# A three-branch mixer layer on 8 cores: bf16 weight pieces, feature-major GLA, convolution taps from PSUM, SiLU gates, DMA transposes, and tiles interleaved

## The chip, the cores and the metric

The kernel runs on the 8 cores of one Trainium2 chip. Each core takes one of the 8 batch entries and runs the same program; nothing is exchanged between cores. The metric is the device time of the slowest core in microseconds (us).

## The reference

Per batch entry, with x of 4096 positions x 1024 features, float32:

```python
h = rms_norm(x, norm_g)
proj = h @ w_in                                   # 1024 -> 4624
u_lru, q, k, v, g_lr, q_xa, gate = split(proj)    # 1024, 256, 256, 512, 16, 512, 2048
u = causal_depthwise_conv(u_lru, conv_w, conv_b)  # width 4
r, i = sigmoid(u @ w_a + b_a), sigmoid(u @ w_i + b_i)          # 8 heads of 128
log_a = -8 * r * softplus(-lam)
y_lru = scan(a=exp(log_a), b=sqrt(1 - exp(2 * log_a)) * (i * u))   # h_t = a_t h_{t-1} + b_t
log_alpha = log_sigmoid(g_lr @ w_g2 + b_g) / 16
cum = cumsum of log_alpha inside chunks of 64
q_dec, k_dec = q / 8 * exp(cum), k * exp(-cum)    # 4 heads, keys 64, values 128
o = tril(q_dec @ k_dec.T) @ v + q_dec @ state     # state: decayed per chunk, plus k.T @ v
y_gla = rms_norm_per_head(o) * gla_norm_g
y_xa = softmax(q_xa @ km.T / sqrt(128)) @ vm      # 256 memory tokens, 4 heads of 128
y = concat(y_lru, y_gla, y_xa) * silu(gate)       # 2048
out = rms_norm(x + y @ w_out, final_norm_g)
```

## The kernel before

The 4096 positions are cut into 16 tiles of 256 (`T`), a tile into two halves of 128 (`j`) and four chunks of 64. Five programs are written out by hand, one per engine; each engine runs its list in order, and counters (semaphores) tie them together. So the order in the lists, and not a scheduler, decides what waits behind what.

*Setup.* SP loads the float32 weights through two staging buffers (`STG`); DVE and ACT convert them to bf16 and multiply the norm gains into them (L552, L556, L561, L757 to L766). Only when weights and memory keys and values are done does the first tile begin.

*A tile.* ACT squares and sums x (L429), POOL makes 1/sqrt (L849, L851), ACT scales x to bf16 (L436), TensorE transposes the 1024 features (`tr`, L317) and ACT copies them from PSUM (L441). From this feature-major tile `HT` TensorE computes the gate blocks (`gate`), the LRU inputs (`lru_u`) and memory queries (`xq`) as 256-column matmuls (L212), and values and q/k position-major as 512-column matmuls (`tok`, L233).

*LRU.* For each of 8 feature chunks ACT copies the projection (L460), POOL does the four taps (L831, L834, L836) and a bf16 copy (L841), TensorE the two gate products (L239, L240), ACT tanh and exponentials (L470 to L476) and, four chunks at a time, the root as logarithm and exponential (L481, L484), DVE the products (L651, L657) and the recurrence (L665), POOL the product with the gate (L859).

*GLA.* `gla_g` takes the decay logits to the position-major form and makes the running sums with float32 matmuls against triangular matrices, then transposes:

```python
e.matmul(out=PB[b][:, 0:256], lhsT=GLR[:, j * 128:(j + 1) * 128], rhs=WG[:, :], start=True, stop=True).then_inc(full[b], 1)
b = begin(("cum", t, j), MM)
e.wait_ge(a_gla, NSUB * t + j + 1)
e.matmul(out=PB[b][:, 0:256], lhsT=CST[:, C_L:C_L + 128], rhs=GLA[:, :], start=True, stop=True)
e.matmul(out=PB[b][:, 256:512], lhsT=CST[:, C_U:C_U + 128], rhs=GLA[:, :], start=True, stop=True).then_inc(full[b], 1)
...
b = begin(("tq", t, j), TB)
e.wait_ge(d_kd, NSUB * t + j + 1)
```

These are L261, then L264 and L265 behind ACT's exponential and logarithm, then the transposes (L274) behind three ACT exponentials and DVE's products.

Each step waits for the one ahead of it on another engine, and TensorE's list has nothing between them. `gla_o` adds the masked and the state part in one bank and makes the state's update; DVE carries the state chunk by chunk (L698, L703). `ones` (L311) sums squares for the head norm, after an ACT square (L536) that stands directly ahead of it.

*Memory attention.* Scores stand with memory tokens on partitions, so the softmax sum is a matmul with ones (L255), DVE divides 128x256 elements (L726), and there is no subtraction of a maximum.

*Gates.* ACT takes tanh(gate/2) (L453), DVE makes (1 + tanh) * gate (L644).

*Output.* `out(t - 1)` runs as one block of 64 matmuls of 512 columns in the middle of tile t (L328); DVE adds the residual (L737), ACT squares, POOL makes 1/sqrt, DVE scales (L740), SP stores.

The matmul groups rotate through small rings of PSUM banks (`TOK` 2, `MM` 4, `OB` 1, `TB` 1).

Of the kernel before, what the change touches and what calls it, by code (L numbers as in the profile page):

```python
# [9 lines left out]
ALU = mybir.AluOpType  # L10

D = 1024
# [3 lines left out]
INW = 4624  # L16
MIXW = 2048
EPS = 1e-6
O_LRU, O_Q, O_K, O_V, O_GLR, O_XQ, O_GATE = 0, 1024, 1280, 1536, 2048, 2064, 2576
NPV = 96  # L20
PV_CONVW, PV_CONVB, PV_BA, PV_BI, PV_LAM, PV_NG, PV_MNG, PV_GNG = 0, 32, 40, 48, 56, 64, 72, 80
C_ID, C_L, C_U, C_SEL, C_ONE, NCC = 0, 128, 256, 384, 386, 514
# [4 lines left out]
HALF = INW // 2  # L27
TOK, MM, OB, TB = (0, 1), (2, 3, 4, 5), (6,), (7,)


def build(S):
# [8 lines left out]
    win_d = dram("w_in", [D, INW])  # L40
    wkv_d = dram("w_mem_kv", [D, D])
    wout_d = dram("w_out", [MIXW, D])
    wa_d = dram("wa", [128, 8 * 128])
    wi_d = dram("wi", [128, 8 * 128])
    pv_d = dram("pvec", [128, NPV])
    wg2b_d = dram("wg2b", [17, 256])
    fgb_d = dram("fgb", [128, D])
# [3 lines left out]
    with contextlib.ExitStack() as es:  # L51
# [5 lines left out]

        W1 = sb("W1", [128, 8, INW], BF16)
        W2 = sb("W2", [128, 16, D], BF16)
        WA = sb("WA", [128, 8, 128], BF16)  # L60
        WI = sb("WI", [128, 8, 128], BF16)
        KT = sb("KT", [128, 4, MEM], BF16)
        VM = sb("VM", [128, 2, 512], BF16)
        FGB = sb("FGB", [128, D])
        CST = sb("CST", [128, NCC])
        IDB = sb("IDB", [128, 128], BF16)
        ONB = sb("ONB", [128, 128], BF16)
        PV = sb("PV", [128, NPV])
# [974 lines left out]
```

## Time and profile before

| | before |
|---|---|
| median of 3 runs | 1944.97 us (1942.6 to 2032.61) |
| profiled execution, its own time | 1943.26 us |
| its span on the slowest core | 1941.7 us |
| busy share of PE, DVE, ACT, POOL | 64%, 43%, 53%, 43% |
| mean granted TensorE clock, core 3 | 0.777 of full speed |
| HBM read, written | 68.03 MB, 16.78 MB |

The span is the time from the first to the last instruction of the slowest core; 1.6 us of the execution lie around it. Busy times are sums over the span; a group is named by its line, engine, operation and tiles. PE is TensorE's matmuls, PEld its weight loads.

### The profile page before, as it was taken

Reading aid. Unit: us, or ns where it says so; the run is one execution under the profiler, and the core shown is the slowest. Engines: PE = TensorE matmul, PEld = TensorE weight load, DVE = VectorE, ACT = ScalarE, POOL = GpSimd, SP = SyncE. Lnnn points to the kernel's source line nnn. Section 1 sums busy time; section 2 is a strip of 40 time slices with the busy share of each in tenths; the row PEclk is TensorE's granted clock in tenths of the full one; section 3 lists DMA queues with packets and bytes.
Section 4 is the critical chain, followed back from the end, with each engine's and each line's share of the span. In section 5 each row is a group of like instructions: output and inputs, shape, how many; then the busy total and the mean of one; then the engine's idle time right before and its main releaser. Section 6 shows DMA issues by size and latency. Waiting matters only on the chain.

```text
span 1941.7 us, 28512 instructions; the slowest of 8 cores (1936.1 to 1941.7 us)
## 1 busy us (share of the span) xinstructions
PE 1249.2 (64%) x7456; PEld 808.6 (42%) x7456; DVE 836.2 (43%) x1566; ACT 1027.2 (53%) x1906; POOL 839.6 (43%) x1740
## 2 busy tenths in 40 slices
PE   0027677676848676775867767685767677585774
PEld 0014444444535353443534444453545354353442
DVE  1211635435363534445253544535353453635354
ACT  1325755555475555556465555547555555646443
POOL 0004544534544544444544453453454444454442
PEclk9997777787867777786877777786777878787777
DMA  7940001010010101001010101001010100101010
GB/s 247 330 166 22 12 1 66 1 55 12 11 55 1 66 1 66 1 24 42 1 66 1 66 1 55 12 1 66 1 66 1 66 1 22 45 1 66 1 44 22
DMA packets 19327, 86.63 MB, mean 45 GB/s; under 512 B 2001, under 2 KB 2018, under 8 KB 18146
## 3 DMA queue, kind: packets, MB, share of 16 engines
q1 hardware_dynamic: 19170, 84.81, 12.5%
q8 instruction: 65, 1.06, 0.2%
q14 instruction: 92, 0.75, 0.1%
HBM read 68.03 MB, written 16.78 MB: 44 GB/s over the span
## 4 chain that ended last, share of the span: by engine, by line
PE 33%; ACT 27%; issue 18%; POOL 9%; DVE 7%; DMA 5%; ACTq 1%; DVEq 0%; POOLq 0%; SPq 0%
PE pb L212 11%; PE pb L233 7%; PE pb L328 4%; POOL lu L836 4%; ACT L470 4%; DMA stg<-w_in 3%; POOL LT L834 3%; ACT ltr L470 2%; ACT SG L453 2%; ACT L516 2%; ACT HT L441 2%; ACT lm L484 2%; ACT lm L476 2%; PE pb L264 2%; PE ptb L317 2%
## 5 line engine op out<-in xcount | busy, mean ns | idle before, releaser
L212 PE MATMUL pb<-HT,W 128*128 128x256 bf16 (+1 forms) x3712 | 574.1, 322 | 34.4 <-ACT HT L441 21.9
L212 PEld LDWEIGHTS pb<-HT,W 128*128 128x128 bf16 (+1 forms) x3712 | 423.1, 115 | 165.1 <-issue 46.7
L836 POOL TENSOR_TENSOR lu<-lu,LT 128x256 f32<-128x256 f32 x384 | 280.1, 729 | 58.0 <-POOL LT L834 1.4
L644 DVE SCALAR_TENSOR_TENSOR SG<-SG,pb 128x512 bf16<-128x512 bf16 x128 | 87.7, 685 | 342.8 <-ACT SG L453 342.7
L328 PE MATMUL pb<-W,YT 128*128 128x512 bf16 x1024 | 226.5, 382 | 8.4 <-POOL YT L866 8.4
L834 POOL TENSOR_SCALAR LT<-lu,PV 128x256 f32<-128x256 f32 x384 | 193.5, 504 | 44.1 <-POOL lu L836 44.1
L429 ACT ACTIVATE hb<-xl 128x1024 bf16<-128x1024 f32 x64 | 67.5, 1055 | 222.1 <-DVE xl L737 212.8
L651 DVE SCALAR_TENSOR_TENSOR liu<-lti,lu 128x256 bf16<-128x256 f32 x128 | 76.2, 595 | 244.3 <-ACT lti L471 242.9
L828 POOL COPY lu<-UH 128x3 f32<-128x3 f32 x128 | 23.8, 186 | 345.4 <-ACT lu L460 339.0
L328 PEld LDWEIGHTS pb<-W,YT 128*128 128x128 bf16 x1024 | 100.8, 99 | 128.4 <-issue 12.7
L856 POOL COPY HST<-lh 128x1 f32<-128x1 f32 x128 | 26.0, 203 | 281.8 <-DVE lh L665 281.8
L233 PE MATMUL pb<-W,HT 128*128 128x512 bf16 x512 | 144.1, 438 | 0.0
L665 DVE TENSOR_TENSOR_SCAN lh<-la,HST,lm 128x256 f32<-128x256 f32 x128 | 108.6, 849 | 31.5 <-DVE lm L657 20.6
L453 ACT ACTIVATE SG<-pb 128x512 bf16<-128x512 f32 x128 | 75.9, 593 | 87.1 <-PE pb L212 77.6
L726 DVE RECIPROCAL rd<-pb 128x256 f32<-128x256 f32 x64 | 111.7, 1746 | 5.6 <-PE pb L255 5.6
L253 PE MATMUL pb<-ex,VM 128*128 128x256 bf16 x128 | 34.9, 370 | 119.2 <-ACT ex L494 85.7
L239 PE MATMUL pb<-lub,WA 128*128 128x256 bf16 x128 | 45.5, 355 | 94.8 <-DVE SG L644 57.6
L311 PE MATMUL pb<-GSQ,ONB 128*128 128x512 bf16 x32 | 16.2, 505 | 127.8 <-ACT GSQ L536 127.8
L866 POOL TENSOR_TENSOR YT<-rd,SG 128x256 bf16<-128x256 f32 x64 | 43.1, 674 | 122.9 <-DVE rd L728 122.9
L698 DVE SCALAR_TENSOR_TENSOR S<-S,DEC,pb 64x128 f32<-64x128 f32 x256 | 88.3, 345 | 3.1 <-issue 0.2
L470 ACT ACT_TABLE_LOAD x64 | 82.1, 1283 | 13.9 <-PE pb L240 13.2
L740 DVE SCALAR_TENSOR_TENSOR xl<-xl,SS,FGB 128x1024 f32<-128x1024 f32 x32 | 41.1, 1284 | 111.3 <-POOL SS L851 111.3
(121 smaller groups left out, 2268.3 us busy)
## 6 DMA issues: line engine op xcount, KB each, us to landing
xl<-x SPq DMA_DIRECT2D x64, 512.0 KB, 4.8
stg<-w_in SPq DMA_DIRECT2D x8, 2312.0 KB, 12.1
out<-xl SPq DMA_DIRECT2D x32, 512.0 KB, 2.7
stg<-w_out SPq DMA_DIRECT2D x4, 2048.0 KB, 10.7
stg<-w_mem_kv SPq DMA_DIRECT2D x2, 2048.0 KB, 10.5
MX<-mem SPq DMA_DIRECT2D x2, 512.0 KB, 7.1
FGB<-fgb SPq DMA_DIRECT2D x1, 512.0 KB, 5.9
stg<-wa SPq DMA_DIRECT2D x1, 512.0 KB, 6.9
```

Of the source, the lines that this page charges most:

```text
L212: m = e.matmul(out=PB[b][0:width, off:off + T], lhsT=W1[:, dc, col:col + width], rhs=HT[:, dc, :], start=(dc == 0), stop=(dc == 7))
L233: m = e.matmul(out=PB[b][:, :], lhsT=HT[:, dc, j * 128:(j + 1) * 128], rhs=W1[:, dc, col:col + 512], start=(dc == 0), stop=(dc == 7))
L328: m = e.matmul(out=PB[b][:, :], lhsT=YT[:, fc, j * 128:(j + 1) * 128], rhs=W2[:, fc, nh * 512:(nh + 1) * 512], start=(fc == 0), stop=(fc = ...
L453: e.activation(out=SG[:, 2 * p:2 * p + 2, :], in_=PB[b][:, 0:2 * T].rearrange("p (c t) -> p c t", c=2), func=AF.Tanh, scale=0.5).then_inc( ...
L470: e.activation(out=Ltr[s][:, :], in_=PB[b][:, 0:T], func=AF.Tanh, scale=0.5, bias=dp(c)).then_inc(a_tr, 1)
L644: e.scalar_tensor_tensor(out=SG[:, 2 * p:2 * p + 2, :], in0=SG[:, 2 * p:2 * p + 2, :], scalar=1.0, in1=PB[b][:, 0:2 * T].rearrange("p (c t ...
L651: e.scalar_tensor_tensor(out=Liu[c % 4][:, :], in0=Lti[c % 2][:, :], scalar=1.0, in1=Lu[c % 2][:, :], op0=ALU.add, op1=ALU.mult).then_inc( ...
L665: e.tensor_tensor_scan(out=Lh[c % 2][:, :], data0=La[c % 4][:, :], data1=Lm[c % 4][:, :], initial=HST[:, c:c + 1], op0=ALU.mult, op1=ALU.a ...
L698: m = e.scalar_tensor_tensor(out=S32[psl, kc, :], in0=S32[psl, kc, :], scalar=DEC[psl, kc, k:k + 1], in1=PB[b][psl, kc * 256 + hh * 128:kc ...
L726: e.reciprocal(out=RD[h % 2][:, :], in_=PB[b][:, T:2 * T]).then_inc(d_rc, 1)
L834: e.tensor_scalar(out=LT[:, :], in0=lr[:, k:k + T], scalar1=pv(PV_CONVW + c * 4 + k), scalar2=0.0, op0=ALU.mult, op1=ALU.add).then_inc(p_c ...
L836: e.tensor_tensor(out=lu[:, :], in0=lu[:, :], in1=LT[:, :], op=ALU.add).then_inc(p_cs, 1)
```

## The change

It rewrites all five lists. The mathematics stays.

- *Weights.* The host lays `w_in` out in nine pieces of 512 columns (and a small one for the decay rank), `w_mem_kv` in two, `w_out` in four. POOL issues DMAs that write them to SBUF as bf16; staging and conversion on DVE and ACT go. The norm gains move into the scaling of x (`xn`, DVE), the GLA norm gain into 4 of 16 row blocks of `w_out` (`w2g`, DVE, once).
- *Start.* The weight DMAs stand in POOL's list between its other work, and tiles 0 and 1 and the memory keys and values are begun as pieces land.
- *Transposes.* From tile 2 on x goes to feature-major by a DMA transpose on SP's queue (`trx`, 128x1024, two a tile); likewise the decayed keys (`trk`, 128x512, one) and the softmax weights (`tp`, 128x1024, two). TensorE transposes only tiles 0 and 1 and the memory.
- *LRU.* Three positions of halo stand ahead of each tile's features (copied by POOL, `halo`), and `u` is a matmul of 259 columns, so that all four taps read one PSUM bank: tap 3 and the bias on ACT (`tap0`), three on DVE (`taps`). POOL keeps the bf16 copy, the product with the root (`bx`) and the product with the gate (`y`). The root works on pairs of chunks, 512 wide.
- *GLA.* Logits, decays, q and k stay feature-major. The running sum is a DVE scan over 512 elements with a mask that restarts it at each chunk (`cscan`). The decayed q is written into a zeroed tile (`QZ`), so that heads need no masks on the state.
- *Memory attention.* Scores stand with positions on partitions; DVE takes the row maximum (`mx`), ACT exponentiates and sums in one instruction (`pe_`), DVE divides the weights (`nrm`).
- *Gates.* ACT evaluates SiLU into the buffer that is then multiplied in place by the branches and fed to the output projection.
- *Order.* One loop step takes the back of tile t-1, the front of tile t and the output of t-2 (and the first quarter of the output of t-1); the output projection is four blocks of 16 matmuls that stand apart.

```diff
+            def u(t, c):
...
+                    m = e.matmul(out=PB[b][:, 0:T + 3], lhsT=W1[:, P_L + c // 4, dc, (c % 4) * 128:(c % 4 + 1) * 128], rhs=HT[t % 2][:, dc, HALO - 3:HALO + T], start=(dc == 0), stop=(dc == 7))
...
+            def tap0(t, c):
...
+                e.activation(out=LU[:, n % 4, :], in_=PB[b][:, 3:3 + T], func=AF.Identity, scale=pv(PV_CONVW + 4 * c + 3), bias=pv(PV_CONVB + c)).then_inc(a_tap0, 1)
...
+            def silu(t, p):
...
+                e.activation(out=sg[:, i:i + 2, :], in_=PB[b][:, :].rearrange("p (c t) -> p c t", c=2), func=AF.Silu).then_inc(free[b], 1)
...
+            def taps(t, *cs):
+                for i, kk in enumerate((2, 1, 0)):
+                    for c in cs:
...
+                            e.wait_ge(d_tap, 2 * first + (i - 1) * len(cs) + (n - first) + 1)
+                        m = e.scalar_tensor_tensor(out=LU[:, n % 4, :], in0=PB[b][:, kk:kk + T], scalar=pv(PV_CONVW + 4 * c + kk), in1=LU[:, n % 4, :], op0=ALU.mult, op1=ALU.add)
...
+            def cscan(t):
+                e.wait_ge(*released("lo", t))
+                e.tensor_tensor_scan(out=CUM[:, :, :].rearrange("p c t -> p (c t)"), data0=CST[:, C_RM:C_RM + 512], data1=CUM[:, :, :].rearrange("p c t -> p (c t)"), initial=0.0, op0=ALU.mult, op1=ALU.add).then_inc(d_cum, 1)
...
+            def w1l(p):
+                e.dma_start(out=W1[:, p, :, :].rearrange("p c n -> p (c n)"), in_=w1_d[p]).then_inc(ld_w1[p], 16)
...
+            def trx(t, j):
+                e.wait_ge(d_xn, NSUB * t + j + 1)
+                e.wait_ge(*filled(*last_ht[t - 2]))
+                e.wait_ge(p_halo, t - 1)
+                e.dma_start_transpose(out=HT[t % 2][:, :, HALO + j * 128:HALO + (j + 1) * 128], in_=HB[j][:, :]).then_inc(s_ht[j], 16)
...
+            for t in range(T0, NT + 2):
+                if 0 <= t < NT:
+                    trx(t, 0)
+                if 0 <= t - 2 < NT:
+                    lxo(t - 2, 0)
+                    lxo(t - 2, 1)
+                    tp(t - 2, 1)
+                if 0 <= t + 1 < NT:
+                    lxa(t + 1, 0)
+                if 0 <= t - 1 < NT:
+                    trk(t - 1)
+                if 0 <= t - 2 < NT:
+                    st(t - 2, 0)
+                if 0 <= t < NT:
+                    trx(t, 1)
...
```

TensorE around the GLA work of a tile. Before, the row of logits, sums, chunk decays and transposes for one half (names: `GLA` log-decays, `CST` triangles, `QD`, `KD` decayed q and k):

```order
L212 MATMUL pb<-HT,W 128x256 x16
L261 MATMUL pb<-WG,GLR 128x256
L264 MATMUL pb<-GLA,CST 128x256
L265 MATMUL pb<-GLA,CST 128x256
L268 MATMUL pb<-CST,GLA 128x2 x2
L274 MATMUL ptb<-IDB,QD 128x128 x2
L274 MATMUL ptb<-IDB,KD 128x128 x2
L233 MATMUL pb<-W,HT 128x512 x8
```

After, the state update (L321) and the first score block (L309) of a tile, in the steady loop (`ht` features, `KTM` transposed keys):

```order
L247 MATMUL pb<-ht,W 128x256 x32
L321 MATMUL pb<-vt,KTM 64x128 x16
L241 MATMUL pb<-UB,WAI 128x256
L242 MATMUL pb<-UB,WAI 128x256
L247 MATMUL pb<-ht,W 128x256 x16
L309 MATMUL pb<-QZ,KD 128x128 x4
L247 MATMUL pb<-ht,W 128x256 x16
```

The four steps in a row are gone; between two GLA steps stand 16 or 32 projection matmuls that need only the features.

TensorE around the output projection. Before:

```order
L239 MATMUL pb<-lub,WA 128x256
L240 MATMUL pb<-lub,WI 128x256
L212 MATMUL pb<-HT,W 128x256 x8
L328 MATMUL pb<-W,YT 128x512 x64
L212 MATMUL pb<-HT,W 128x256 x16
L299 MATMUL pb<-atm,vt 128x64
```

After, from the first block of tile t-1's output to the second (`sgl`, `SGX` the gate buffers that hold y):

```order
L234 MATMUL pb<-ht,W 128x259 x8
L375 MATMUL pb<-W,sgl 128x512 x8
L375 MATMUL pb<-W,SGX 128x512 x8
L234 MATMUL pb<-ht,W 128x259 x8
L341 MATMUL pb<-GSQ,CST 128x512
L234 MATMUL pb<-ht,W 128x259 x8
L241 MATMUL pb<-UB,WAI 128x256
L242 MATMUL pb<-UB,WAI 128x256
L375 MATMUL pb<-W,sgl 128x512 x8
```

The block of 64 became blocks of 16 with LRU work between them, and the head-norm sum (L341) has projections on both sides.

ACT around the LRU root and the GLA norm. Before (L481, L484 root; L536 square, L541, L543 norm):

```order
L460 ACTIVATE lu<-pb 128x256
L429 ACTIVATE hb,SS<-xl 128x1024 x2
L453 ACTIVATE SG<-pb 128x512
L481 ACTIVATE lm<-lm 128x256 x4
L484 ACTIVATE lm<-lm 128x256 x4
L536 ACTIVATE GSQ<-pb 128x512
L541 ACTIVATE GRS<-pb 128x512
L543 ACTIVATE GRS<-GRS 128x512
```

After (L624, L629 root, L619 its square; L595 `tap0`; L612 decay; L675 the square of the norm):

```order
L639 ACTIVATE sgl<-pb 128x512
L646 ACTIVATE GLR<-pb,PV 128x256
L624 ACTIVATE LM<-LM 128x512
L595 ACTIVATE LU<-pb,PV 128x256 x2
L612 ACTIVATE LA<-LA,DP 128x256 x2
L629 ACTIVATE LM<-LM 128x512
L619 ACTIVATE LM<-LA 128x512
L675 ACTIVATE GSQ<-pb 128x512
```

The square no longer stands directly ahead of the logarithm that waits for TensorE's sum of it; the two steps of the root have the next tile's taps between them.

## Rows read from the trace of the kernel before

**Rows 1.** The page: the span, and busy time of each engine.

```profile
span 1941.7 us, 28512 instructions; the slowest of 8 cores (1936.1 to 1941.7 us)
...
PE 1249.2 (64%) x7456; PEld 808.6 (42%) x7456; DVE 836.2 (43%) x1566; ACT 1027.2 (53%) x1906; POOL 839.6 (43%) x1740
```

**Rows 2.** The page's 40 slices: granted TensorE clock in tenths, GB/s moved.

```profile
PEclk9997777787867777786877777786777878787777
...
GB/s 247 330 166 22 12 1 66 1 55 12 11 55 1 66 1 66 1 24 42 1 66 1 66 1 55 12 1 66 1 66 1 66 1 22 45 1 66 1 44 22
```

**Rows 3.** The page: the chain that ended last, by engine.

```profile
PE 33%; ACT 27%; issue 18%; POOL 9%; DVE 7%; DMA 5%; ACTq 1%; DVEq 0%; POOLq 0%; SPq 0%
```

**Rows 4.** Waits: engine line, released by: us in total, times, longest.

```profile
PE pb L311 <- ACT GSQ L536: 127.8, 32, 5.7
...
PE pb L253 <- ACT ex L494: 85.7, 16, 5.7
PE pb L264 <- ACT GLA L516: 82.5, 32, 2.9
```

**Rows 5.** Line 441, the copy of the transposed features, two a tile.

```profile
L441 ACT ACTIVATE HT<-ptb x32: 1004/1024/1025, 149.8 to 1804.2; 128x1024 bf16<-128x1024 bf16 x32
```

**Rows 6.** Windows of 5 us in one tile: stretch, length, busy (count), granted clock.

```profile
1035.00:1040.00 5.00, 5.00 (x47) 4.38 (x45) 0.00 (x0) 1.96 (x4) 2.57 (x6) 1.00 0.00 0
...
1050.00:1055.00 5.00, 2.97 (x12) 2.59 (x13) 1.48 (x3) 1.06 (x5) 4.05 (x8) 0.50 0.00 0
```

**Rows 7.** Timeline of PE in that tile: start, us, line, merged count.

```profile
1035.19 5.40 PE L212 MATMUL pb<-HT,W 128*128 128x256 bf16 x48
...
1047.04 0.69 PE L261 MATMUL pb<-WG,GLR 17*128 17x256 f32 x2
...
1074.21 13.98 PE L328 MATMUL pb<-W,YT 128*128 128x512 bf16 x64
```

**Rows 8.** Timeline of ACT, three neighbours of one LRU chunk.

```profile
1061.15 0.47 ACT L471 ACTIVATE lti<-pb,DP 128x256 f32<-128x256 f32 x1
1061.51 0.60 ACT L475 ACTIVATE la<-ltr,DP 128x256 f32<-128x256 f32 x1
1062.00 0.59 ACT L476 ACTIVATE lm<-ltr,DP 128x256 f32<-128x256 f32 x1
```

**Rows 9.** ACT by line and shape: count, busy us, mean ns, idle before.

```profile
L470 ACT ACT_TABLE_LOAD x64 | 82.1, 1283 | 13.9 <-PE pb L240 13.2
...
L453 ACT ACTIVATE SG<-pb 128x512 bf16<-128x512 f32 x128 | 75.9, 593 | 87.1 <-PE pb L212 77.6 <-POOL YT L866 7.9 <-POOL YT L859 1.2
L429 ACT ACTIVATE hb<-xl 128x1024 bf16<-128x1024 f32 x64 | 67.5, 1055 | 222.1 <-DVE xl L737 212.8 <-DMA xl<-x 9.3
...
L429 ACT ACTIVATION_READ_ACCUMULATOR hb<-xl 128x1 f32 x64 | 12.2, 191 | 0.0
```

**Rows 10.** Timeline of DVE: start, us, line, shape, idle before.

```profile
1073.19 0.43 DVE L651 SCALAR_TENSOR_TENSOR liu<-lti,lu 128x256 bf16<-128x256 f32 x1 [2.05 <-ACT lti L471]
1073.53 1.42 DVE L698 SCALAR_TENSOR_TENSOR S<-S,DEC,pb 64x128 f32<-64x128 f32 x4
...
1087.10 1.28 DVE L740 SCALAR_TENSOR_TENSOR xl<-xl,SS,FGB 128x1024 f32<-128x1024 f32 x1 [5.03 <-POOL SS L851]
...
1093.23 0.68 DVE L644 SCALAR_TENSOR_TENSOR SG<-SG,pb 128x512 bf16<-128x512 bf16 x1
...
1096.64 0.75 DVE L665 TENSOR_TENSOR_SCAN lh<-la,HST,lm 128x256 f32<-128x256 f32 x1 [0.24 <-DVE lm L657]
```

**Rows 11.** POOL by line: a tap's sum of two tiles.

```profile
L836 POOL TENSOR_TENSOR lu<-lu,LT 128x256 f32<-128x256 f32 x384 | 280.1, 729 | 58.0 <-POOL LT L834 1.4
```

**Rows 12.** DMA issues on the page: count, KB each, median us to landing.

```profile
xl<-x SPq DMA_DIRECT2D x64, 512.0 KB, 4.8
```

**Rows 13.** Windows of core 0 and core 4 (one of each die), same stretch.

```profile
1074.00:1088.00 14.00, 12.44 (x74) 6.44 (x72) 3.84 (x5) 3.22 (x6) 8.20 (x19) 1.00 0.09 37
...
1074.00:1088.00 14.00, 12.79 (x75) 6.59 (x74) 3.85 (x5) 3.11 (x6) 8.20 (x19) 1.00 0.09 37
```

More of the change, by code:

```diff
@@ new lines, in begin, with w1, ht_ready @@
+            def begin(key, ring, release=None):
+                b, before = take(key, ring, release)
+                if before is not None:
+                    e.wait_ge(*before)
+                return b
+            def w1(p):
+                e.wait_ge(ld_w1[p], 16)
+            def ht_ready(t):
+                if t < 2:
+                    e.wait_ge(a_ht, NSUB * (t + 1))
+                else:
+                    for j in range(NSUB):
+                        e.wait_ge(s_ht[j], 16 * (t - 1))
@@ new lines, in pe_program @@
+            lg(0, 7)
+            g(0, 2)
+            g(1, 1)
+            sc(0, 0, 1)
+            u(1, 3)
+            att(0, 1)
+            lg(1, 0)
+            g(0, 6)
+            sc(0, 1, 0)
+            g(0, 3)
+            lg(1, 1)
+            g(0, 5)
+            v(1, 0)
+            o(0, 0)
+            u(1, 4)
+            u(1, 5)
+            g(0, 7)
+            ones(0, 0)
+            g(0, 4)
+            g(1, 0)
+            xq(1, 0)
+            lg(1, 2)
+            v(1, 1)
@@ new lines, in dve_program @@
+            cum(0)
+            cscan(0)
+            mxn(1)
+            scan(0, 0)
+            taps(0, 6)
+            kd(0)
+            qz(0)
+            iu(0, 4)
+            scan(0, 1)
+            nx(1)
+            iu(0, 5)
+            taps(0, 7)
+            taps(1, 0, 1)
+            cum(1)
+            upd(0, 0)
+            scan(0, 2)
+            w2g(0)
+            iu(0, 6)
+            iu(0, 7)
+            mx(0, 0, 0)
+            upd(0, 1)
+            scan(0, 3)
+            mask(0, 0)
@@ new lines, in dve_program @@
+            taps(1, 2)
+            w2g(1)
+            upd(0, 2)
+            mask(0, 1)
+            scan(0, 4)
+            mx(0, 0, 1)
+            taps(1, 3)
+            iu(1, 0)
+            iu(1, 1)
+            upd(0, 3)
+            scan(0, 5)
+            xn(2, 0)
+            taps(1, 4, 5)
+            scan(0, 6)
+            nrm(0, 0)
+            scan(0, 7)
+            iu(1, 2)
+            mx(0, 1, 0)
+            ygla(0, 0)
+            mx(0, 1, 1)
+            yxa(0, 0)
+            nrm(0, 1)
```

1994 lines of the change are left out of this document (1196 added, 798 removed).

## The prediction

> **What bounds the kernel now.** The page's busy shares come first: no engine is busy for more than 64% of the span [rows 1]. The chain that ended last then says whose time it is, and it is spread over PE, ACT, issue, POOL and DVE [rows 3]; no one engine sets the end, the lists wait for each other in turn. Line 441 gives the beat: its first execution is at 149.8 us and its 32nd at 1804.2, which is 15 tiles and some 2 us between the halves of a tile, so about 110 us a tile [rows 5]. The span is then 150 us of setup, 16 x 110 = 1760 and some 30 at the end. The waits say what fills the 110 us: TensorE stands for the head-norm square, for the softmax exponentials and for the decay logarithm, 296 us in these three rows alone [rows 4], each time with nothing in its list that it could do instead. The windows show a second price of that: a full stretch runs at a granted clock of 1.00 (2.4 GHz), one that was waiting at 0.50 (1.2 GHz) [rows 6]. In the slices the clock stays between 0.7 and 0.8 for nearly the whole span, and only the first three slices move weights at a rate that counts, 247, 330 and 166 GB/s [rows 2].
>
> **What one tile costs each engine after the change.** I count instructions in the new lists and price them by rows of the old kernel.
>
> *PE.* At full clock 256 columns take 5.40/48 = 0.1125 us and 512 columns 13.98/64 = 0.218 us [rows 7]. LRU inputs 64 (259 columns), gates 128, q and k 32, memory queries 32, LRU gate products 16, scores 8: 280 x 0.1125 = 31.5. Values 16, output 64, norm sums 2: 82 x 0.218 = 17.9. The float32 logits are two calls like the one of 0.69 us [rows 7]: 1.4. The rest is small: 48 matmuls of 128 columns (half of 0.1125 each), 16 of 64, and 8 of the decay rank that share the array by columns: 4. Together 55 us. The transposes of x (16 matmuls), of q and k, the float32 running sums and the ones-sums of the softmax are gone; the same count for the old list gives about 62, in 110 us.
>
> *ACT.* With one pointer operand a 256-wide instruction starts 0.36 us after its neighbour, with two 0.49 [rows 8]. Tanh 16 x 0.36 = 5.8; tap 3 and decays 16 x 0.49 = 7.8; softmax exponentials 8 x (0.36 + 0.19 for reading the sum [rows 9]) = 4.4; logits 0.4. Instructions of 512 are 34 a tile (12 of the root, 8 SiLU, 14 others); 593 ns [rows 9] less an overlap of 0.1 makes 0.5 each, 17.0. Four squares of 1024 with their sums, 1.15 each, 4.6. The built program has 131 table loads instead of 162, that is 8.2 a tile at 1283 ns [rows 9]: 10.5. The sum is 50.5 us, against 1027/16 = 64 before with its setup.
>
> *DVE.* 256-wide 0.34 from start to start, 512-wide 0.68 less the same overlap, 1024-wide 1.28 less it, 128-wide 0.355, a scan 0.75, and 0.24 where an instruction waits for the one ahead [rows 10]. Taps 24 and LRU inputs 8: 10.9; the four chunks whose taps go alone wait twice each: 1.9; scans 8 and one of twice the width: 7.5; 512-wide 19 (residual, row maximum, masks, products): 11.4; 1024-wide 4: 4.8; state 8: 2.8; softmax division, not in the trace in this shape, between 1.2 and 3.4, taken as 2.4. Together 42 us. Taps are what this engine gains, and the gate products and the 128x256 reciprocals what it loses.
>
> *POOL.* 16 products at 0.73 [rows 11], two of twice the width, and some 32 small instructions under 0.43 each: below 29 us, from 840/16 = 52. It leaves every path; its four-tap chain per chunk was ahead of the gate products.
>
> *SP's queue.* Five transposes, four loads of x and two stores a tile, in order. SP waits for the normalised x of a tile and for the last reader of the feature buffer before it issues `trx`; behind that stand the loads for the residual, the softmax transpose and the store. They are wanted half a tile later, so I cost the queue at nothing as long as its eleven transfers fit in one beat. No row shows a DMA transpose. A plain load of 512 KB lands after 4.8 us [rows 12], so a transpose of 256 KB is at least 2.4; at ten times less per byte it is 24, and 4.5 of that size are between 11 and 108 us a tile. I take the low end, since that row is the only DMA between memory and SBUF that I have, and keep the other for the range. The Trainium skill (DMA: Bandwidth & Descriptors, Latency and other measured facts) gives 261 GB/s for a DMA transpose with a strided middle dimension; by that 256 KB are an estimated 1 us, and the queue is far from full. No run so far shows it.
>
> **From the tile to the time.** The floor of the beat is PE's 55 us, with ACT close at 50.5. If TensorE kept the mean clock that it has now, 0.777, its work would take 55/0.777 = 70.8. I take the middle, 63 us. For less than 70.8 speaks that the new list puts 16 to 48 projection matmuls between dependent steps, which is the pattern of the stretch at clock 1.00 [rows 6]. Against 55 speaks that the main ring has 4 banks, and a bank of LRU inputs is held through one ACT and three DVE instructions, on engines that are then busy for 80% and 67% of the beat. So 8 us a tile go to waits and cold clock.
>
> The start reads 39 MB: nine pieces of 2.1, memory weights 4.2, output weights 8.4, six loads of x 3.1, the rest 4.4. At 330 GB/s, the best slice, that is 118 us, at the mean of the first three slices, 248, 157 [rows 2]; I take 138. Under it lie nine tenths of tile 0, a third of tile 1 and the memory products, about 80 us of TensorE. If POOL's other work holds the DMAs in its list back, this cover is thin and the start lengthens one for one.
>
> The loop has 14 full steps, one of some 0.65 (no front) and the last three output blocks, 3 x 16 x 0.218 = 10.5, with about 9 for residual, square, root, scaling and store. That is 138 + 14.65 x 63 + 20 = 1081 us of span. The profiled execution lay 1.6 us above its span and the median 1.7 above that: 1085 us.
>
> **Rivals.**
>
> *The clock does not stay up.* All eight cores now want TensorE for almost nine tenths of the time. In the trace the longest dense stretch is the output projection; core 0 and core 4 are busy for 12.4 and 12.8 of 14 us there, at a granted clock of 1.00 on both dies [rows 13], which speaks against this but says nothing of longer ones. With a mean of 0.777 and no other wait the beat is 70.8 and the time 138 + 1037 + 20 + 3 = 1198; with 0.81 to 0.75 it is 1155 to 1235. The Trainium skill (TensorE: Matmul & The Clock Gate, Part 1) states that a peak-current limit holds a die at 13/16 of the clock while three of its cores run dense matmuls; by that the floor is an estimated 67.7 us and the time about 1155. The trace does not agree in the stretch of 14 us. Chance 0.18.
>
> *The lists still alternate.* Five hand-written lists and one 4-bank ring could meet the same fate: TensorE waits for a bank, ACT for TensorE. At the old ratio of work to beat, 62 in 110, the beat is 98 and the time about 1595; half of that loss gives 80 and 1333. The waits of a bank-release kind are few in the old trace, where the three largest are data waits [rows 4], so 0.13, over 1235 to 1600.
>
> *PE is simply full.* A beat of 55 to 58.5 gives 965 to 1015, with the faster start 945. For it speaks that ACT and DVE have room; against it, that they have little. Chance 0.12.
>
> *The transposes fill SP's queue, and the kernel is slower.* SP is one queue in order; if 4.5 transposes of 256 KB take longer than the beat, they are the beat. It decides from 63/4.5 = 14 us each; at (1984 - 161)/14.65 = 124 us a tile, 28 us each, the kernel is 2% slower than before. Nothing in the trace excludes that, and the plain transfer at 2.4 us for as many bytes is far from it. Chance 0.05, of which 0.04 end slower.
>
> **How the numbers follow.** The forecast (beat 58.5 to 67, 1015 to 1145) has 0.52; the other cases take 0.18, 0.13, 0.12 and 0.05. From 985 to 1250 all of the forecast and of the clock case and half of the full-PE case lie inside, and a small part of the alternating case: just under 8 in 10. Faster by over 2%, which is about what a measurement of this kernel can tell from no change, holds for all but the last: 0.95; within 2% 0.01; slower 0.04.
>
> **What would show it.** In the changed profile the feature transposes repeat every 63 us (55 to 71); PE is busy for 85% or more of a middle window and PEclk stands at 9 in the slices after the start; ACT is busy for about 50 us of each beat, DVE 42, POOL under 29; the first loop step begins at 118 to 157 us; a transpose on SP lands within 14 us of its issue. PEclk at 8 with PE at 9 tenths would be the clock case; PE under 7 tenths with waits on bank releases the alternating one; PE waiting for the features' or keys' transposes the last. The forecast is wrong above all if waits cost clearly more or less than the 8 us that I give them in each beat, since each us there is 15 us of time.

## The result, and the profile after

The changed kernel takes 979.55 us (median of 8 runs, 978.36 to 980.84) where the kernel before takes 1944.37 on the same chip: a ratio of 0.504 (95% interval 0.5034 to 0.5046). The prediction was 1085 us with a range of 985 to 1250, so the direction and the kind of bound came as forecast and the size did not: the time is 105 us below the forecast and 5 below the range. What happened is the case that had 0.12, "PE is simply full". Times and ratios here and below are of executions in which the cores of both dies ran alike; in one execution each of five experiments, and in none of the nine of this kernel, one die's cores had a lower mean clock (0.80 to 0.92) and the execution took 1 to 9% longer.

The page of the changed kernel, which answers to [rows 1 to 3]: span, busy times, clock and GB/s in 40 slices of 24.5 us, and the chain that ended last.

```profile
span 978.0 us, 26420 instructions; the slowest of 8 cores (975.8 to 978.0 us)
...
PE 875.2 (89%) x7039; PEld 629.2 (64%) x7104; DVE 694.7 (71%) x1320; ACT 825.5 (84%) x1603; POOL 429.9 (44%) x830
...
PEclk9988879999999999999999999999999999999988
...
GB/s 202 160 149 182 177 80 98 125 56 110 71 92 88 83 87 40 141 22 112 60 115 66 94 87 82 88 54 127 37 118 38 115 66 93 88 39 79 37 76 55
...
PE 79%; issue 5%; DMA 5%; ACT 4%; DVE 4%; POOL 1%; DVEq 0%; SPq 0%; ACTq 0%; POOLq 0%
```

The chain is the first thing to read. Before, it went from engine to engine; now 79% of it is TensorE alone. A window of 700 us in the loop (stretch, length, busy time of PE, PEld, DVE, ACT, POOL, clock, DMA share, GB/s), on the slowest core of each die, answers to [rows 6, 13]; core 0 first, then core 4:

```profile
200.00:900.00 700.00, 693.24 (x5723) 501.43 (x5722) 558.29 (x1071) 657.70 (x1288) 343.14 (x651) 1.00 0.31 80
...
200.00:900.00 700.00, 690.59 (x5669) 500.77 (x5719) 557.46 (x1069) 657.72 (x1292) 341.45 (x649) 1.00 0.30 80
```

TensorE is busy for 99% of it at a granted clock of 1.00, ScalarE for 94%, VectorE for 80%, GpSimd for 49%.

The beat: `trx`, the feature transpose that took the place of line 441 [rows 5], and TensorE's second output block in the first and in the 15th loop step.

```profile
L1450 SPq DMA_TRANSPOSE ht<-hb x28: 1237/1310/2594, 151.7 to 873.4; - x28
```

```profile
161.50 1.89 PE L375 MATMUL pb<-W,sgl 128*128 128x512 bf16 x8
...
911.68 1.89 PE L375 MATMUL pb<-W,sgl 128*128 128x512 bf16 x8
```

(911.68 - 161.50)/14 = 53.58 us a tile; 690.59/700 of that is 52.9 us of work, 0.7 us are waits. The first loop step starts at 161.5, and 66.3 us remain after the 15th. In the row of `trx` 13 tiles and the distance between the two halves, 0.47 of a tile, lie between first and last; (last - first)/13.47 is used below for the beat of every run.

All of TensorE's waits over the span, the six longest, against [rows 4] (line waited on, releaser, total, times, longest):

```profile
PE ptb L382 <- DMA WAI<-wai: 25.3, 1, 25.3
PE pb L241 <- POOL UB L1262: 17.2, 3, 12.9
PE pb L301 <- ACT GLR L646: 11.9, 1, 11.9
PE pb L332 <- ACT P L705: 5.8, 1, 5.8
PE pb L263 <- DVE IU L959: 3.8, 1, 3.8
PE pb L375 <- POOL sgl L1277: 3.3, 1, 3.3
```

Where 128 and 86 us of waits for one step of ScalarE stood, these are single waits (three for L241), at the start or, for L332 and L375, in the 15th loop step, which has no next tile's front. The prices, in the timeline of one tile (start, us, merged count), and of the engine lines (count, busy, mean ns, idle before); they answer to [rows 7 to 12], TensorE first, then ScalarE and VectorE:

```profile
408.28 1.91 PE L247 MATMUL pb<-ht,W 128*128 128x256 bf16 x16
410.03 0.38 PE L349 MATMUL pb<-KT,XQ 128*128 128x256 bf16 x2
...
415.28 1.89 PE L263 MATMUL pb<-W,ht 128*128 128x512 bf16 x8
417.01 0.22 PE L332 MATMUL pb<-atm,vt 128*128 128x128 bf16 x1
```

```profile
402.54 0.51 ACT L604 ACTIVATE LA<-pb,DP 128x256 f32<-128x256 f32 x1
402.90 0.49 ACT L605 ACTIVATE pb<-pb,DP 128x256 f32<-128x256 f32 x1
```

```profile
406.78 1.28 DVE L918 SCALAR_TENSOR_TENSOR hb<-xl,RSA,NGB 128x1024 bf16<-128x1024 f32 x1
407.97 0.69 DVE L1063 TENSOR_TENSOR SGX<-pb,SGX 128x512 bf16<-128x512 f32 x1
```

```profile
L624 ACT ACT_TABLE_LOAD x47 | 60.3, 1283 | 1.7
```

```profile
L1269 POOL TENSOR_TENSOR LM<-LM,IU 128x256 f32<-128x256 f32 x128 | 92.7, 739 | 87.1 <-ACT LM L629 87.0
```

```profile
xl<-x SPq DMA_DIRECT2D x64, 512.0 KB, 3.9
...
PT<-P SPq DMA_TRANSPOSE x32, 2.8
...
ht<-hb SPq DMA_TRANSPOSE x28, 3.4
KTM<-KD SPq DMA_TRANSPOSE x16, 3.5
```

The prices of 0.36 us from one tanh to the next, of 1.28 and 0.69 on VectorE and of 1283 ns for a table load came as taken. From start to start 16 matmuls of 256 columns take 1.75 us and 8 of 512 take 1.73, 0.109 and 0.216 each; a DMA transpose lands 2.8 to 3.5 us after its issue (median of each kind).

### The profile page after: what moved, and what is told of

The parts are those of the page before. It is cut to its first block, busy times and chain, and to the rows that moved or that the text cites. A ratio compares the mean times of both kernels' runs of the same rounds, so it can differ in the third digit from the quotient of the medians.

```text
span 978.0 us, 26420 instructions; the slowest of 8 cores (975.8 to 978.0 us)
## 1 busy us (share of the span) xinstructions
PE 875.2 (89%) x7039; PEld 629.2 (64%) x7104; DVE 694.7 (71%) x1320; ACT 825.5 (84%) x1603; POOL 429.9 (44%) x830
## 4 chain that ended last, share of the span: by engine, by line
PE 79%; issue 5%; DMA 5%; ACT 4%; DVE 4%; POOL 1%; DVEq 0%; SPq 0%; ACTq 0%; POOLq 0%
PE pb L247 31%; PE pb L375 19%; PE pb L234 12%; PE pb L263 5%; DMA MX<-mem 3%; DMA W2G<-w 2%; PE pb L301 1%; PE pb L360 1%; PE pb L241 1%; PE pb L349 1%; PE pb L242 1%; PE pb L309 1%; PE pb L335 1%; PE pb L332 1%; PE pb L341 1%
## 5 line engine op out<-in xcount | busy, mean ns | idle before, releaser
L247 PE MATMUL pb<-ht,W 128*128 128x256 bf16 x3072 | 364.8, 274 | 8.0 <-DVE IU L959 2.8
L247 PEld LDWEIGHTS pb<-ht,W 128*128 128x128 bf16 x3072 | 298.5, 98 | 57.8 <-issue 14.3
L945 DVE SCALAR_TENSOR_TENSOR LU<-pb,PV,LU 128x256 f32<-128x256 f32 x384 | 171.0, 479 | 109.7 <-ACT LU L595 95.2
L234 PE MATMUL pb<-ht,W 128*128 128x259 bf16 x1024 | 139.6, 283 | 6.2 <-issue 2.4
L1269 POOL TENSOR_TENSOR LM<-LM,IU 128x256 f32<-128x256 f32 x128 | 92.7, 739 | 87.1 <-ACT LM L629 87.0
L234 PEld LDWEIGHTS pb<-ht,W 128*128 128x128 bf16 x1024 | 100.0, 100 | 35.5 <-issue 13.9
L375 PE MATMUL pb<-W,sgl 128*128 128x512 bf16 x481 | 118.2, 383 | 4.9 <-POOL sgl L1277 3.3
L375 PE MATMUL pb<-W,SGX 128*128 128x512 bf16 x498 | 118.0, 380 | 0.0
L967 DVE TENSOR_TENSOR_SCAN LM<-LA,HST,LM 128x256 f32<-128x256 f32 x128 | 94.3, 765 | 10.9 <-POOL LM L1269 10.4
L1277 POOL TENSOR_TENSOR sgl<-sgl,LM 128x256 bf16<-128x256 bf16 x128 | 94.4, 738 | 0.0
L595 ACT ACTIVATE LU<-pb,PV 128x256 f32<-128x256 f32 x128 | 70.5, 556 | 27.7 <-PE pb L234 27.4
L375 PEld LDWEIGHTS pb<-W,SGX 128*128 128x128 bf16 x512 | 50.1, 98 | 60.6 <-issue 0.3
L1262 POOL CAST UB<-LU 128x256 bf16<-128x256 f32 x128 | 50.8, 397 | 84.5 <-DVE LU L945 84.3
L375 PEld LDWEIGHTS pb<-W,sgl 128*128 128x128 bf16 x512 | 50.2, 98 | 52.1 <-issue 5.3
L604 ACT ACTIVATE LA<-pb,DP 128x256 f32<-128x256 f32 x128 | 61.0, 477 | 16.4 <-PE pb L242 15.9
L612 ACT ACTIVATE LA<-LA,DP 128x256 f32<-128x256 f32 x128 | 69.5, 595 | 0.2
L263 PE MATMUL pb<-W,ht 128*128 128x512 bf16 x238 | 57.5, 384 | 6.8 <-DVE IU L959 3.8
```

Of the source, the lines that this page charges most:

```text
L234: m = e.matmul(out=PB[b][:, 0:T + 3], lhsT=W1[:, P_L + c // 4, dc, (c % 4) * 128:(c % 4 + 1) * 128], rhs=HT[t % 2][:, dc, HALO - 3:HALO + ...
L247: m = e.matmul(out=PB[b][:, off + i * T:off + (i + 1) * T], lhsT=W1[:, piece, dc, (c0 + i) * 128:(c0 + i + 1) * 128], rhs=HT[t % 2][:, dc, ...
L263: m = e.matmul(out=PB[b][:, :], lhsT=HT[t % 2][:, dc, HALO + j * 128:HALO + (j + 1) * 128], rhs=W1[:, P_V, dc, :], start=(dc == 0), stop=( ...
L375: m = e.matmul(out=PB[b][:, :], lhsT=sg[:, i, j * 128:(j + 1) * 128], rhs=W2[:, fc, nh * 512:(nh + 1) * 512], start=(fc == 0), stop=(fc == ...
L595: e.activation(out=LU[:, n % 4, :], in_=PB[b][:, 3:3 + T], func=AF.Identity, scale=pv(PV_CONVW + 4 * c + 3), bias=pv(PV_CONVB + c)).then_i ...
L604: e.activation(out=LA[:, np_ % 3, n % 2, :], in_=PB[b][:, 0:T], func=AF.Tanh, scale=0.5, bias=dp(c)).then_inc(a_tr, 1)
```

## The experiments

Each kernel is the changed one with the edit shown, or an earlier run with it where the text says so. Ratios are to the kernel before, timed beside it; the beat is read from the `trx` row.

**Half of the output projection.**

```diff
                 for fc in range(16):
...
+                    if fc < 8:
+                        continue
```

> Leaves out the recurrent branch's share of the output projection (contraction blocks 0 to 7 of 16), so the output lacks that share; 32 of TensorE's 512-column matmuls a tile go (32 x 0.216 = 6.9 us), nothing on the other engines. Theory A (TensorE's own work is the beat of 53.6 us, the others are hidden): the beat falls until ScalarE with its 50.1 us of work a tile takes over, to 50.5 to 51.5 us, and the whole to 979.5 - 14.65 x 2.1 to 3.1 = 934 to 949 us. Rival B (ScalarE, 94 per cent busy, and its chains already set the beat together with TensorE): the beat stays within 0.7 us of 53.6, 969 us or more. Rival C (TensorE alone counts, and ScalarE's 94 per cent is stretched waiting): the whole 6.9 us come off, 878 to 890 us.

Measured: 976.03 us, ratio 0.502 (0.5008 to 0.5032); beat 53.5 us (53.4 to 53.5 on the eight cores, where the changed kernel has 53.6 to 53.7). My theory at that point, that TensorE alone sets the beat, falls: 6.9 us of its work a tile are gone and 3.5 us of 979.5 came back in all. The window of the run (core 1) shows whose list is as long:

```profile
200.00:900.00 700.00, 634.13 (x5308) 456.44 (x5307) 557.17 (x1071) 658.88 (x1291) 338.67 (x650) 0.98 0.30 80
```

ScalarE is busy for the same 94%, TensorE now for 91%. ScalarE's waits for another engine are few in the changed kernel's window of 200 to 900 us, and these rows hold all of them: 31.8 us, 2.4 a tile, so its own list, with the gaps between dependent steps, is 51.2 us.

```profile
ACT LU L595 <- PE pb L234: 18.3, 19, 1.6
ACT sgl L639 <- PE pb L247: 7.7, 14, 1.1
ACT LA L604 <- PE pb L242: 4.9, 13, 0.4
ACT SGX L639 <- PE pb L247: 0.9, 1, 0.9
```

**Five, then two, more ScalarE copies a step.**

```diff
+            def pad():
+                pads[0] += 1
+                junk_free(a_pad, pads[0])
...
+                e.activation(out=JUNK[:, :], in_=NGB[:, :], func=AF.Copy).then_inc(a_pad, 1)
...
                     eqk(t - 1)
+                    pad()
...
                     silu(t - 1, 4)
+                    pad()
```

(the first two places; the run with five has three more, behind `gsq(t - 1, 0)`, `xc(t, 0)` and `ex(t - 1, 1)`)

> Five more ScalarE copies of 128x1024 into a scratch tile in every step of the loop, at five places of its list, some 5 x 1.0 = 5 us a tile by the neighbouring 1024-wide row (1.06 us); nothing else changes. ScalarE's work goes from 50.1 to about 55.1 us a tile, past TensorE's 52.9. Theory A: the longer list sets the beat, 55.3 to 56.5 us, so 16 steps x 1.7 to 2.9 = 27 to 46 us more, 1007 to 1026 us. Rival B (ScalarE bounds already): all of 5 us a step is added, 16 x 5 = 80, 1055 us or more. Rival C (ScalarE has hidden slack): under 990 us.

Measured: 1035.25 us, ratio 0.5329 (0.5312 to 0.5346); beat 57.5 us, 3.9 more for 4.8 of work. That lies between the theories: the cost is neither hidden nor whole. ScalarE's own 51.2 and 4.8 make 56.0 us; its waits for TensorE's convolution pieces, 16.6 of 700 us or 1.4 a tile, fill what is left.

> Two more ScalarE copies of 128x1024 in every step of the loop (two of the five places of the run with five, which cost 3.5 us a step for 4.8 us of work). Theory A2: ScalarE's own 51.2 us become 53.1, and with its waits, which shrink from 2.3 to 0.5 to 1.5 us, the beat is 53.7 to 54.6 us: 981 to 996 us. Rival B (ScalarE alone, its waits fixed): 1.9 us a step, 1010 us or more.

Measured: 996.29 us, ratio 0.5129 (0.5121 to 0.5136); beat 54.9 us, 1.3 more for 1.9 of work, just above the range of theory A2 (53.7 to 54.6 us, 981 to 996).

**ScalarE's squares cut, alone and with the half projection.**

```diff
-                e.activation(out=JUNK[:, :], in_=XL[xbuf["A", t, j] % 3][:, :], func=AF.Square, accum_out=SSA[:, s:s + 1]).then_inc(a_sqa, 1)
+                e.activation(out=JUNK[:, 0:8], in_=XL[xbuf["A", t, j] % 3][:, 0:8], func=AF.Square, scale=128.0 ** 0.5, accum_out=SSA[:, s:s + 1]).then_inc(a_sqa, 1)
```

(and the same in `sqo`)

> ScalarE's four sums of squares a tile run over 8 of the 1024 columns (scaled so that the sizes stay), so the two norms use an estimate; 4 x 1.04 us from start to start become 4 x 0.25, some 3.1 us a tile less on ScalarE, TensorE as it is. After the run without half of the output projection had not gained, theory A2: two in-order lists are equally long, TensorE's 52.9 us and ScalarE's 51.2 of its own plus 2.3 of waits on a loop through VectorE and GpSimd, and the beat of 53.6 is the longer of the two. Then this run alone gains only the 0.3 to 0.7 us a tile down to TensorE's work: 968 to 976 us. Rival B (ScalarE alone sets the beat): all 3.1 us a tile, 928 to 940 us.

Measured: 974.87 us, ratio 0.502 (0.5012 to 0.5028); beat 53.5. As theory A2 has it; ScalarE alone (rival B) falls. TensorE is busy for 99% of the window as before and ScalarE for 89%, so it is TensorE's list that is full.

> Both cuts together: no recurrent half in the output projection (TensorE 6.9 us a tile less) and sums of squares over 8 columns (ScalarE 3.1 us a tile less). Theory A2 (the beat is the longer of two lists): the cut that gained 0.2 us a tile alone now lets ScalarE's shorter list show, beat 50.1 to 50.8 us, 924 to 938 us. Rival B (ScalarE alone): the same as the short squares alone, both 928 to 940 us. Rival D (neither list, but a chain through VectorE and GpSimd, sets the beat): 965 us or more here and in the run with short squares alone.

Measured: 963.18 us, ratio 0.4958 (0.495 to 0.4966); beat 52.8. Theory A2 falls here and rival D holds: with 6.9 us less on TensorE and 3.1 less on ScalarE the beat is only 0.8 us shorter, though neither list is full. The window (core 6), and the waits that TensorE then has in it:

```profile
200.00:900.00 700.00, 627.94 (x5329) 456.69 (x5366) 568.57 (x1083) 625.56 (x1304) 339.11 (x657) 1.00 0.30 81
```

```profile
PE pb L247 <- DVE IU L961: 17.3, 15, 1.5
PE pb L241 <- DVE LU L947: 15.9, 13, 1.3
PE pb L234 <- POOL ht L1257: 12.0, 13, 1.0
```

So steps that wait for each other across the lists should close a loop of 52.8 us, just under TensorE's 52.9 us of work in the changed kernel.

**Which loop?** I took the one through the last convolution taps, and changed the run with both cuts:

```diff
                     th(t, 2)
+                    tap0(t, 4)
                     ea(t, 0)
+                    tap0(t, 5)
                     enx(t)
-                    tap0(t, 4)
                     lnx(t)
-                    tap0(t, 5)
...
-                    cum(t)
                     taps(t, 4, 5)
+                    cum(t)
```

> On top of the run with both cuts (963 us, beat about 52.5 us although TensorE then has 46 us of work a tile and ScalarE 48), two exchanges of order and no other work: ScalarE does the first taps of convolution pieces 4 and 5 ahead of the exponentials and logarithm of the decay, and VectorE the other taps of these pieces ahead of the decay's minimum. Theory D (the beat of the run with both cuts is one closed chain through four in-order lists: TensorE's piece, ScalarE's first tap, VectorE's taps, the bank that they hold, TensorE's next piece; ScalarE's table load, two exponentials and logarithm stand in it, some 4 us): the chain loses 1 to 3 us a tile, 918 to 950 us. Rival E (the beat there is set by VectorE's and ScalarE's own work and their order elsewhere): within 5 us of 963.

Measured: 982.38 us, ratio 0.5056 (0.5045 to 0.5067); beat 54.1, 1.3 us longer instead of 1 to 3 shorter. Both outcomes that I had written down were wrong. TensorE's wait for the bank of the taps hardly shrank (14.4 us in 13 times, from 15.9), and a wait for the bank that VectorE's product of the GLA output holds came new:

```profile
PE pb L360 <- DVE SGX L1038: 21.1, 13, 1.6
```

The loop itself stands in the trace of the run with both cuts. There the chain that ended last goes round once a tile (core 6; start, us, what):

```profile
417.25 1.07 PE pb L234 x8
...
419.67 0.47 ACT LA L606
...
425.10 0.54 DVE LU L947 x2
...
427.43 0.24 POOL ht L1257
...
431.16 0.61 ACT CUM L669
...
440.86 0.75 DVE LM L969
...
448.37 0.33 DVE IU L961
...
449.15 3.65 PE pb L247 x32
```

A gate block of TensorE (L247) needs the bank that VectorE's product `IU` frees. From there the chain runs 22.2 us along TensorE's list to a convolution piece, 6.1 along ScalarE's, 2.1 through the taps, 0.2 through GpSimd's halo copy, 3.3 on TensorE, 9.6 on ScalarE up to the softmax exponentials and 7.8 on VectorE back to the bank; with 1.4 us between the pieces that is 52.8. It does so in 10 of the 12 tiles from 237 to 872 us (the lines are of the one from 396 to 449); in the other two it stays on ScalarE's list in the middle and takes as long. With the exchange the taps are off the chain, and the middle from ScalarE's first piece to VectorE's is some 1.4 us shorter (20.7 to 21.0 from 22.1 to 22.4). But TensorE's stretch is 25.0 us: ScalarE's decay exponentials now stand behind the first tap of piece 4, which TensorE computes after an output block. In 8 of 12 tiles this chain passes the wait at L360, in four ScalarE's list alone, in the same time. So the exchange made the loop longer where it enters ScalarE's list, and no engine's work makes the 52.8 us.

**A ring of three banks in the loop.**

```diff
+            ra[0] = (0, 1, 2)
             for t in range(T0, NT + 2):
```

(`ra[0]` stands in `u`, `lg`, `g`, `v`, `xq`, `glr`, `out` where `RA`, four banks, stood)

> In the loop the ring of four PSUM banks in which projections, gate matmuls and output blocks take turns has three (the fourth lies idle); the work and its order on every engine stay. It asks whether the waits that my forecast put on held banks (8 us a tile) are absent because the ring is deep enough. Theory A (a bank is held about as long as two or three blocks of TensorE's list last, 1.7 to 3.5 us each): one bank less brings waits for banks of 3 to 8 us a tile, 1025 to 1100 us, and the waits appear on TensorE behind VectorE's taps and additions. Rival (the engines that empty the banks keep up far ahead, depth is not what counts): under 990 us.

Measured: 1180.35 us, ratio 0.6071 (0.6057 to 0.6086); beat 67.3 us, 13.7 more for one bank, above the range of theory A. Window and the first waits (core 4):

```profile
200.00:900.00 700.00, 583.24 (x4489) 401.76 (x4528) 442.17 (x846) 530.45 (x1027) 267.04 (x517) 0.96 0.23 65
```

```profile
PE pb L377 <- DVE LU L948: 61.6, 21, 3.2
PE pb L377 <- ACT XQ L698: 20.3, 11, 2.2
```

They are waits for banks: an output block (L377) needs the bank whose taps VectorE still adds. 117 of 700 us are idle, 11.2 a tile where it was 0.7, and the other 3.2 of the 13.7 are longer matmuls; the mean clock of 0.96 alone makes 2.2 of them (52.9/0.96 - 52.9).

**The mixing undone on TensorE's list.** Five small blocks of the older tile behind each other:

```diff
                     g(t - 1, 3)
+                    att(t - 1, 1)
+                    sc(t - 1, 1, 0)
+                    pvm(t - 1, 0)
+                    sc(t - 1, 1, 1)
+                    o(t - 1, 0)
                 if 0 <= t < NT:
                     glr(t)
...
```

> On TensorE's list alone, five small blocks of the older tile (second score block of the linear attention, both score blocks and the first value block of the memory attention, first output block of the linear attention) stand together behind the older tile's last gate piece, ahead of the next tile's low-rank, convolution and query pieces, instead of between them; work and the other lists stay. Theory A (what the mixing buys is that each wait for another engine's step or for a transpose is covered by a projection block of the other tile): TensorE waits at these five places for row maximum, transpose, mask and state, 2 to 6 us a tile, 1010 to 1070 us. Rival (inputs of these blocks are ready long ahead, and mixing buys nothing at this place): under 990 us.

Measured: 1005.44 us, ratio 0.517 (0.5154 to 0.5186); beat 55.5, 1.9 more, a little under the range of the theory, and at one place instead of five: TensorE is idle for 1.7 us a tile, 1.0 more than before, and 0.7 of it stands at the value block, whose bank waits for VectorE's state (core 6, 200 to 900 us).

```profile
PE pb L360 <- DVE sa L1022: 9.1, 11, 1.2
```

Then two blocks of the tile before that as well:

```diff
                     out(t - 2, 0, 1)
+                    pvm(t - 2, 1)
+                    out(t - 2, 1, 0)
                 if 0 <= t - 1 < NT:
                     k(t - 1)
...
```

> The mixing undone further on TensorE's list alone: besides the five small blocks of the older tile that cost 1.7 us a tile together, the older tile's second value block of the memory attention and its third output block stand right behind the second output block, ahead of the next convolution and score pieces, instead of between them. Theory (waits that the mixing covers): the second value block waits for its transpose, and the convolution pieces come later, 1 to 4 us a tile more than the run with the five blocks: 1020 to 1065 us. Rival (only the first five blocks were covered by the mixing): within 6 us of that run's 1005.

Measured: 1144.43 us (1140.51 to 1154.82), ratio 0.588 (0.5865 to 0.5895); beat 64.2 us (core 0; 64.2 to 64.5 on six cores, 65.4 on the two slowest), 10.7 us more than the changed kernel, far more than I expected, and not by the wait that I expected. One wait carries most of it (core 3, 200 to 900 us; core 0 has the same row), and TensorE's timeline shows what follows it:

```profile
PE pb L241 <- DVE xl L915: 71.7, 11, 6.9
```

```profile
563.34 3.57 PE L247 MATMUL pb<-ht,W 128*128 128x256 bf16 x16
```

A gate product needs the bank of the third output block, whose residual VectorE adds later in its list, 6.5 us of standing a tile. The 16 matmuls behind it take 3.57 us instead of 1.91, at a granted clock of 0.50; the clock in the whole window is 0.93. On core 0 the idle time is 7.8 us a tile more than in the changed kernel and the matmuls take 2.8 us more. The other lists were left as they were, so this prices a mismatch between lists, not a best unmixed order.

**The start.** Third quarter of the output weights without a staging tile, memory squares and two weight waits later:

```diff
-                    a = e.tensor_scalar(out=W2[:, 8 + 2 * i + m, :], in0=W2G[:, m, :], scalar1=pv(PV_GNG + 2 * i + m), scalar2=None, op0=ALU.mult)
+                    a = e.tensor_scalar(out=W2[:, 8 + 2 * i + m, :], in0=W2[:, 8 + 2 * i + m, :], scalar1=pv(PV_GNG + 2 * i + m), scalar2=None, op0=ALU.mult)
...
-            msq(0)
             tap0(0, 0)
-            msq(1)
             glrc(0)
             tap0(0, 1)
+            msq(0)
             sqa(1, 1)
             tap0(0, 2)
+            msq(1)
...
-            e.wait_ge(ld_wai, 16)
-            e.wait_ge(ld_wg, 16)
```

(the two waits move into the first `lg` and `glr`)

> Only the part ahead of the loop: the third quarter of the output weights is loaded as bf16 by GpSimd's queue like the other quarters and scaled in place by VectorE, instead of through a staging tile of 32-bit values in two loads; the squares of the memory rows stand later in ScalarE's list; TensorE waits for two small weights where it first uses them. Theory A (the start is long because in-order lists stand behind these loads: TensorE 25.3, 11.9 and 12.9 us in three waits, two of them behind what is moved): 12 to 25 us less, 954 to 968 us. Rival (the DMA engines, 92 to 100 per cent busy until 125 us, set the start, and the wait moves to the next piece): 972 us or more.

Measured: 972.08 us, ratio 0.5002 (0.4994 to 0.5009), 7.5 us less. Of the three waits two went and the first shrank to 15.0 us, but a new one of 20.2 us came; TensorE's rows, then ScalarE's:

```profile
PE pb L243 <- POOL UB L1262: 23.9, 4, 20.2
PE ptb L386 <- DVE hb L920: 15.0, 1, 15.0
```

```profile
ACT JUNK L713 <- DMA MX<-mem: 18.7, 1, 18.7
```

By the number alone the rival held; the rows say that ScalarE's list still stood behind a load, now with a recurrent gate behind it. So the memory's squares, roots and products moved on, in ScalarE's, GpSimd's and VectorE's lists (`msq`, `rsm`, `mxn`), once and once more:

```diff
-            msq(0)
             sqa(1, 1)
             tap0(0, 2)
-            msq(1)
...
             th(0, 2)
+            msq(0)
             hte(1, 1)
...
             th(0, 3)
+            msq(1)
```

> The start of the run with 972 us, in which TensorE still stood 20.2 us behind ScalarE's squares of the second memory row block (its load landed at 52 us); here squares, reciprocal root and normalisation of the memory rows stand later in the lists of ScalarE, GpSimd and VectorE, behind the first three recurrent gates. Theory A (in-order lists behind late loads make the start long): 8 to 18 us less than 972, 954 to 964 us. Rival (the loads themselves, 92 to 100 per cent of the DMA engines, set the start; the memory path and the output weights come later instead): 968 us or more.

Measured: 958.78 us, ratio 0.4935 (0.4927 to 0.4942).

```diff
             th(0, 3)
-            msq(1)
             tap0(0, 4)
...
             lnx(0)
+            msq(1)
```

> The start once more, from the run with 959 us: TensorE still stood 10.8 us (46 to 57 us) behind a recurrent gate whose ScalarE step came after the squares of the second memory row block, which waited 6.1 us for their load; here these squares, their reciprocal root and the normalisation come another few steps later in the three lists. Theory A (a list behind a late load): 3 to 9 us less, 950 to 956 us. Rival (the loads set the start by now): within 2 us of 959.

Measured: 954.57 us, ratio 0.4906 (0.4877 to 0.4935), 25 us below the changed kernel with the same work. The transposes of the loop now run

```profile
L1448 SPq DMA_TRANSPOSE ht<-hb x28: 1237/1315/2003, 126.0 to 847.0; - x28
```

from 126.0 where they ran from 151.7; the beat is the same 53.5. Theory A, which gave too much in the first of the three runs, holds in the other two.

## Why the prediction missed

*The bound: right.* TensorE's list sets the beat of the changed kernel; ScalarE's (51.2) and the loop across the lists (52.8) are close behind. The loop's 52.8 is that of the run with both cuts; in the changed kernel the chain that ended last stays on TensorE from 401 to 620 us without a break. Work by the window, as busy share of 53.58 us, beside the terms: TensorE 52.9 (priced 55), ScalarE 50.3 (50.5), VectorE 42.7 (42), GpSimd 26.1 (below 29). TensorE was 2 us too dear; 1.0 of it is that the merged rows of 48 and 64 matmuls that I divided hold the tail of the last one (280 x 0.003 and 82 x 0.002). The softmax division on VectorE, 2.4 us in the forecast without a row behind it, took 3.6 (52.3 and 4.9 us in 16 tiles, L1055 and its reciprocals).

*The step that failed* is "8 us a tile go to waits and cold clock". It measured 0.7 us, at a clock of 1.00. I had taken the middle of 55 and of 55 at the clock of before, 0.777; but the clock of before was the trace of waits in another order, no property of the work, so it was no bound for the new lists. My argument for the 8 us, that the 4-bank ring would hold, named a real mechanism in the wrong place: with three banks it costs 13.7 us a tile, with four next to nothing. Likewise the order: regrouping seven blocks on one list costs 10.7 us. The new lists are cut so that TensorE meets neither, and I did not work that out from the order, although the position of each block between its inputs stood there.

*The start* was taken as 138 us and lasted 161.5. The volume was not it. The page's row for the queue of the weight DMAs (packets, MB, share of 16 engines' span) gives 15.5 MB written as bf16, 31 read, in 9.8% of 978 us, 96 us; 31 MB at the 330 GB/s of the forecast are 94:

```profile
q0 software_dynamic: 2448, 15.50, 9.8%
```

In three of its waits TensorE stood 25.3, 11.9 and 12.9 us for one load or for a step behind one. This is the case that I named ("this cover is thin") and did not price: GpSimd, whose list issues the weight loads, stood 34.1 us for ScalarE's square of tile 1 and issued none from 12.9 to 50.8 us, while ScalarE stood 14.7 us for TensorE's first transpose and 11.9 for the memory's load.

```profile
POOL VRA L1227 <- ACT JUNK L575: 36.0, 2, 34.1
```

The DMA engines were busy for 0.92, 0.68, 0.96, 0.96 and 1.02 of the five stretches of 25 us up to 125, and for 0.42 of the rest of the start; so they were not 92 to 100 per cent busy throughout, as I had written for the runs on the start. The third wait is the reverse case: GpSimd's copy stood behind the issue of a load that waited 11.0 us for VectorE's scaling of staged weights. Moving these steps gave 25 us back. In that last run the shares are 0.92, 1.01, 1.02, 0.93 and 0.88, so that little but the loads is left in the start.

*The sum by the measured terms:* the start is 23.5 us longer, 14 steps are 9.4 shorter each, 132 in all, and the end is 66.3 us instead of 0.65 x 63 + 20 = 61. 1081 + 23.5 - 132 + 5 = 978, the span. That 979.55 lies in the 965 to 1015 of "PE is simply full" is in part luck: its beat of 55 to 58.5 was too long and its start of 138 too short.

*The rivals.* The clock stays up: 690 to 693 of 700 us busy at 1.00 on all eight cores, and no core's mean over the span is under 0.967 in any of the nine executions. The peak-current limit of the Trainium skill (TensorE: Matmul & The Clock Gate, Part 1), 13/16 of the clock while three cores of a die run dense matmuls, is not what this trace shows in 700 us of exactly that. SP's queue was cheap: transposes of 256 KB land in 2.8 and 3.4 us, near the lower bound of 2.4 and above the estimated 1 us by the Trainium skill (DMA: Bandwidth & Descriptors, Latency and other measured facts), though this time is from issue to landing with other transfers under way. The lists alternate only where I made them. The DMA transposes against TensorE's were not tried in a run of their own, nor was any other part of the change but the order on TensorE's list; how the 965 us divide among the parts stays open.

## What to carry to other kernels

Price waits from the new order, block by block (what was issued how long before, how many banks are free), not from the old kernel's ratio of work to time: where the projections of another tile stand between all dependent steps, as here, the beat can be the longest list, and the middle between "full" and "as before" was no case of its own. When a kernel is that even, taking work from its busiest engine gives nothing: 6.9 us less gave 0.1 to 0.2, and 10 us less on two engines 0.8, as a loop through four lists was just as long. The chain that ended last shows such a loop. Look then at what lies outside the loop; here the start, where in-order lists stood behind late loads, held 25 us.

## What the runs showed of the hardware

Eight cores with TensorE in use almost without a gap kept a granted clock of 1.00 for 700 us. In the two runs in which TensorE stood for a bank some 8 to 11 us a tile it was 0.96 and 0.93, and 0.50 right behind the 6.5 us wait: such a wait is paid twice, as idle time (10.5 and 7.8 us a tile more) and in slower matmuls (3.2 and 2.8 us).

In the loop ScalarE needed no table load between SiLU and tanh. Its loads stand before the logarithm of the root (47), SiLU (33), tanh (32), the exponential of the decay (14) and five others. The 131 loads at 1283 ns are still 168 us of its 825.
